# Gated DeltaNet layer on eight cores: a state chain of two products a tile, keys multiplied into the inverse ahead of it, and ScalarE's exponentials regrouped

### Which function is being tuned?

```python
h = rmsnorm(x, norm_in_w)
qkv, z_g, b_g, a_g, gate_b, gate_c, h_c, z_c = split(h @ w_in)
q, k, v = silu(causal_depthwise_conv(qkv, conv_qkv_w))   # k, q l2-normalised
beta = sigmoid(b_g);  g = cumsum(-exp(A_log) * softplus(a_g + dt_bias)) in a chunk
A = strict(k*beta @ k^T * decay);  attn_intra = causal(q @ k^T * decay)
u = (1 + A)^-1 (v*beta);  w = (1 + A)^-1 (k*beta*exp(g))
# over the chunks, for each head:
v_new = u_c - w_c @ S
o     = (q*exp(g)) @ S + attn_intra @ v_new
S     = S*exp(g_last) + (k*exp(g_last - g))^T @ v_new
o = rmsnorm(o, gdn_norm_w) * silu(z_g)
# beside it a short gated convolution gives y_c
out = rmsnorm(x + concat(o, y_c) @ w_out, final_norm_w)
```

### What was edited?

In the scan, a tile had three dependent products: K S, then W (V - exp(g) K S), then the update of S. Now the product Wk = -W exp(g) K of all four tiles is made once a unit, off the chain (four products, one copy by ScalarE; VectorE makes the scaled keys Kc), and a tile adds W V (needs no state) and Wk S in one PSUM bank, so that only two dependent products are left. VectorE's step `zt` is gone. The two banks of the scan are now one for each of the two products. Keys and queries have separate buffers (two and four deep). ScalarE's window of Ln and Exp, in which the roots of the output norm stood ahead of the decay matrix `Dm` and the decay row `Ec`, is split: `sk`'s Ln and `Dm`; `Ec` and `sk`'s Exp; and the roots (`roots`), which now write into `td` in place of `rn`. Nominal times move: the window from 25.0 to 23.4, the scan from 60.0 to 64.4; T stays 20 and a tile 5.

```diff
--- before.py
+++ after.py
@@ -25,13 +25,13 @@
 PROJ = {"k": 0.0, "q": 3.2, "v": 10.8}
 CONV = {"k": 6.4, "q": 8.6, "v": 17.6}
 Z_AT = 14.0
-TURN_K, GRAM, TURN_V = 11.0, 12.0, 26.5
-WINDOW = 25.0
+TURN_K, GRAM, TURN_V = 10.4, 12.0, 26.5
+WINDOW = 23.4
 SOLVE, BACK, SPREAD = 21.5, 37.5, 45.0
 WEIGHTS = 6.2
 INV = {"Q": 49.1, "QT": 49.7, "Q2": 52.1, "QU": 52.7, "Q2T": 54.7, "Q2W": 56.9, "Q4T": 57.5, "Q4W": 60.3}
-SCAN, TILE = 60.0, 5.0
-NORM_AT, OUT_AT = 81.9, 87.4
+KEYS_AT, SCAN, TILE = 62.2, 64.4, 5.0
+NORM_AT, ROOT_AT, OUT_AT = 83.6, 86.7, 88.3
 T_CONV = NU * T + 100.0
 T_OUT = T_CONV + 128 * 2.0 + 10.0
 
@@ -61,11 +61,12 @@
             uses.append((o + PROJ[s], o + PROJ[s] + 4.1, ("P" + s, n)))
             uses.append((o + CONV[s], o + CONV[s] + 3.2, ("C" + s, n)))
         uses.append((o + Z_AT, o + Z_AT + 4.2, ("Z", n)))
-        uses.append((o + TURN_K, o + TURN_K + 1.5, ("KT", n)))
+        uses.append((o + TURN_K, o + TURN_K + 2.2, ("KT", n)))
         uses.append((o + GRAM, o + GRAM + 3.4, ("G0", n)))
         uses.append((o + GRAM + 0.4, o + GRAM + 4.2, ("G1", n)))
         uses.append((o + TURN_V, o + TURN_V + 1.6, ("VT", n)))
         uses.append((o + NORM_AT, o + NORM_AT + 4.2, ("N", n)))
+        uses.append((o + KEYS_AT, o + KEYS_AT + 1.6, ("WK", n)))
         for i, at in INV.items():
             uses.append((o + at, o + at + 1.6, (i, n)))
     for m in range(32):
@@ -91,8 +92,7 @@
 
 def chain_use(k, j, i):
 
-    u = 12 * k + 3 * j + i
-    return 5 + u % 2, u // 2
+    return 5 + i, 4 * k + j
 
 
 class Count:
@@ -192,7 +192,9 @@
     g3 = sbe("g3", [128, 8, NT])
     gT = sbe("gT", [128, 128])
     esE.close()
-    kq = sbg("kq", [128, 4, 2, 512], F32R)
+    kq = sbg("kq", [128, 6, 512], F32R)
+    Kc = [sbg(f"Kc{i}", [128, 4, 128], F32R) for i in range(3)]
+    Wk = sbg("Wk", [128, 4, 128], F32R)
     Vs = sbg("Vs", [128, 3, 4, 128], F32R)
     AQ = sbg("AQ", [128, 4, 4, 128], F32R)
     Xoff = sbg("Xoff", [128, 2, 4, 128], F32R)
@@ -217,7 +219,6 @@
     tk = sbg("tk", [128, NT])
     pk = sbg("pk", [128, NT])
     sk = sbg("sk", [128, NT])
-    junk4 = sbg("junk4", [128, 4, 128], BF16)
     Xf = sbg("Xf", [128, 4, 128], F32R)
     Xb = [sbg(f"Xb{i}", [32, 16, 16]) for i in range(2)]
     tw = sbg("tw", [32, 16, 16])
@@ -226,13 +227,11 @@
     UV = sbg("UV", [128, 2, 4, 128], F32R)
     W = [sbg(f"W{i}", [128, 4, 128], F32R) for i in range(2)]
     Ks = [sbg(f"Ks{i}", [128, 4, 128], F32R) for i in range(4)]
-    zt = [sbg(f"zt{i}", [128, 128], F32R) for i in range(2)]
     yv = [sbg(f"yv{i}", [128, 128], F32R) for i in range(2)]
     Sst = [sbg(f"S{i}", [128, 128], F32R) for i in range(2)]
     o2 = sbg("o2", [128, 512], F32R)
     q2 = sbg("q2", [128, 512], F32R)
     og = sbg("og", [128, 512])
-    rn = sbg("rn", [128, 512])
 
 
     esG.close()
@@ -337,9 +336,9 @@
         if k % 4 == 0 and j == 0:
             h.wait_ge(s0_ok, k // 4 + 1)
         elif j:
-            wait_chain_read(h, k, j - 1, 2)
+            wait_chain_read(h, k, j - 1, 1)
         else:
-            wait_chain_read(h, k - 1, 3, 2)
+            wait_chain_read(h, k - 1, 3, 1)
 
     with nc.Block() as block:
 
@@ -457,7 +456,7 @@
                 if n % 4 == 0:
                     yield T * n + SCAN - 0.9
                     if n:
-                        wait_chain_read(pool, n - 1, 3, 2)
+                        wait_chain_read(pool, n - 1, 3, 1)
                     pool.memset(Sst[0][:].bitcast(F32), 0.0).then_inc(s0_ok, 1)
 
             def parts(n):
@@ -493,7 +492,7 @@
                 wait_read(pool, ("Cq", n))
                 if n >= 3:
                     pool.wait_ge(full[7], n - 2)
-                pool.tensor_tensor(out=qc[n % 3][:], in0=kq[:, n % 4, 1, :].bitcast(F32), in1=Ec[:],
+                pool.tensor_tensor(out=qc[n % 3][:], in0=kq[:, 2 + n % 4, :].bitcast(F32), in1=Ec[:],
                                    op=ALU.mult).then_inc(qc_ok, 1)
 
             for quarter in range(4):
@@ -608,13 +607,14 @@
                 yield from conv("v")
 
             def gram(n):
-                r = n % 4
+                r = n % 2
+                pair = slice(r, 3 + n % 4, 2 + n % 4 - r)
                 yield T * n + TURN_K
                 key = ("KT", n)
                 wait_read(pe, ("Ck", n))
                 wait_free(pe, key)
                 for j in range(4):
-                    i = pe.matmul(bank(key)[:, tok(j)], lhsT=kq[:, r, 0, tok(j)], rhs=identr[:], start=True, stop=True)
+                    i = pe.matmul(bank(key)[:, tok(j)], lhsT=kq[:, r, tok(j)], rhs=identr[:], start=True, stop=True)
                 filled(key, i)
                 for half in range(2):
                     yield T * n + GRAM + 0.4 * half
@@ -625,7 +625,7 @@
                     for jj in range(2):
                         j = tok(2 * half + jj)
                         i = pe.matmul(bank(key)[:, jj * 256:(jj + 1) * 256].rearrange("p (a n) -> p a n", a=2),
-                                      lhsT=kq[:, r, 0, j], rhs=kq[:, r, :, j], start=True, stop=True)
+                                      lhsT=kq[:, r, j], rhs=kq[:, pair, j], start=True, stop=True)
                     filled(key, i)
                 yield T * n + TURN_V
                 key = ("VT", n)
@@ -671,6 +671,9 @@
                 wait_read(pe, ("Q2W", n))
                 wait_read(pe, ("Q4T", n))
                 four("Q4W", Q4T, w)
+                yield T * n + KEYS_AT
+                wait_read(pe, ("Q4W", n))
+                four("WK", Kc[n % 3], w)
 
             def scan(n):
                 r = n % 4
@@ -678,24 +681,24 @@
                     t = 4 * r + j
                     s = Sst[t % 2]
                     at = T * n + SCAN + TILE * j
+                    yield at - 0.6
+                    b, _ = chain_use(n, j, 0)
+                    if j == 0:
+                        wait_read(pe, ("VT", n))
+                        wait_read(pe, ("Q4W", n))
+                    wait_chain_free(pe, n, j, 0)
+                    pe.matmul(PB[b][:, 0:128], lhsT=W[n % 2][:, j, :], rhs=Vs[:, n % 3, j, :], start=True, stop=False)
                     yield at
-                    b, _ = chain_use(n, j, 0)
+                    if j == 0:
+                        wait_read(pe, ("WK", n))
                     wait_state(pe, n, j)
-                    wait_chain_free(pe, n, j, 0)
-                    pe.matmul(PB[b][:, 0:128], lhsT=kq[:, r, 0, tok(j)], rhs=s[:], start=True, stop=True).then_inc(full[b], 1)
-                    yield at + 1.5
+                    pe.matmul(PB[b][:, 0:128], lhsT=Wk[:, j, :], rhs=s[:], start=False, stop=True).then_inc(full[b], 1)
+                    yield at + 2.2
                     b, _ = chain_use(n, j, 1)
                     wait_chain_read(pe, n, j, 0)
-                    if j == 0:
-                        wait_read(pe, ("Q4W", n))
                     wait_chain_free(pe, n, j, 1)
-                    pe.matmul(PB[b][:, 0:128], lhsT=W[n % 2][:, j, :], rhs=zt[j % 2][:], start=True, stop=True).then_inc(full[b], 1)
-                    yield at + 3.0
-                    b, _ = chain_use(n, j, 2)
-                    wait_chain_read(pe, n, j, 1)
-                    wait_chain_free(pe, n, j, 2)
                     pe.matmul(PB[b][:, 0:128], lhsT=Ks[r][:, j, :], rhs=yv[j % 2][:], start=True, stop=True).then_inc(full[b], 1)
-                    yield at + 3.3
+                    yield at + 2.5
                     if j == 0:
                         pe.wait_ge(qc_ok, n + 1)
                         if n:
@@ -799,6 +802,7 @@
 
             def project(n):
                 r = n % 4
+                k = n % 2
 
                 def shifted(s):
                     wait_full(act, ("P" + s, n))
@@ -812,15 +816,15 @@
                 shifted("q")
                 yield T * n + CONV["k"] + 2.3
                 wait_full(act, ("Ck", n))
-                if n >= 4:
-                    wait_chain_full(act, n - 4, 3, 0)
-                taken(("Ck", n), act.activation(out=kq[:, r, 0, :], in_=bank(("Ck", n))[:, :], func=AF.Silu))
+                if n >= 2:
+                    wait_full(act, ("G1", n - 2))
+                taken(("Ck", n), act.activation(out=kq[:, k, :], in_=bank(("Ck", n))[:, :], func=AF.Silu))
                 yield T * n + CONV["q"] + 2.3
                 wait_full(act, ("Cq", n))
                 if n >= 4:
                     act.wait_ge(qc_ok, n - 3)
                     act.wait_ge(q2_ok, n - 3)
-                taken(("Cq", n), act.activation(out=kq[:, r, 1, :], in_=bank(("Cq", n))[:, :], func=AF.Silu))
+                taken(("Cq", n), act.activation(out=kq[:, 2 + r, :], in_=bank(("Cq", n))[:, :], func=AF.Silu))
                 yield T * n + PROJ["v"] + 3.3
                 shifted("v")
                 yield T * n + Z_AT + 3.8
@@ -837,33 +841,34 @@
             def window(n):
 
 
+                yield T * n + WINDOW if n >= 0 else 12.0
                 h = slice(4 * (n % 4), 4 * (n % 4) + 4)
```

(100 more changed lines are left out.)

### What does the profiler show before the change?

How to read it: one execution, slowest core, us unless ns; L and a number is a source line. 1 busy time by engine, 2 the same in 40 slices (tenths; PEclk the granted TensorE clock), 3 DMA queues, 4 the chain that set the end, 5 groups by cost and what they waited for, 6 DMA issues and landing times.

```text
span 1212.5 us, 22804 instructions; the slowest of 8 cores (1188.6 to 1212.5 us)
## 1 busy us (share of the span) xinstructions
PE 1012.9 (84%) x5317; PEld 624.6 (52%) x5317; DVE 588.4 (49%) x1510; ACT 573.8 (47%) x1090; POOL 579.7 (48%) x1437
## 2 busy tenths in 40 slices
PE   1386888888888888888888888876859999999997
PEld 1244655555555556556655566565424444444443
DVE  2633455655655655654555555543413444433343
ACT  3644456557567566566566655643212222222222
POOL 1106666666666666666566665660324444440000
PEclk9997899999999999998899989975879999999999
DMA  9403122122122112122112211200682222202443
GB/s 211 143 30 51 33 47 48 35 47 49 34 47 51 42 38 51 42 39 49 33 42 44 44 32 45 43 18 2 136 142 35 36 36 35 36 1 85 159 139 122
DMA packets 74719, 71.22 MB, mean 59 GB/s; under 512 B 39744, under 2 KB 56928, under 8 KB 74592
## 3 DMA queue, kind: packets, MB, share of 16 engines
q1 hardware_dynamic: 54032, 48.75, 14.0%
q0 software_dynamic: 20560, 21.01, 12.0%
HBM read 71.80 MB, written 18.94 MB: 75 GB/s over the span
## 4 chain that ended last, share of the span: by engine, by line
PE 45%; DMA 16%; DVE 15%; issue 12%; ACT 6%; SPq 3%; POOL 1%; DVEq 1%; ACTq 0%; POOLq 0%
PE p_pb L729 16%; PE p_pb L744 9%; DMA s_Grow<-scr_g 7%; PE p_pb L645 5%; PE p_pb L580 4%; PE p_pb L593 3%; DVE s_Xf L1010 3%; DMA s_wbuf<-wsg 3%; PE p_pb L692 2%; DMA s_UVc<-scr_uv 2%; DVE s_junk L987 2%; DVE s_td L1032 2%; DVE s_zt L1072 2%; DMA scr_x<-s_Xf 2%; DVE s_UV L1044 1%
## 5 line engine op out<-in xcount | busy, mean ns | idle before, releaser
L729 PE MATMUL p_pb<-s_hT,s_wbuf 128*128 128x512 bf16 x1024 | 225.8, 384 | 13.0 <-DMA s_wbuf<-wsg 13.0
L580 PE MATMUL p_pb<-s_hT,s_wbuf 128*128 128x512 bf16 x768 | 236.5, 398 | 0.0
L481 POOL TENSOR_TENSOR s_tw<-s_Xb,s_UVb 32x15 f32<-32x15 f32 (+7 forms) x480 | 137.7, 287 | 100.4 <-DMA s_Xb<-scr_x 52.3
L484 POOL TENSOR_TENSOR s_UVb<-s_UVb,s_tw 32x15 f32<-32x15 f32 (+7 forms) x480 | 151.4, 315 | 69.9 <-POOL s_tw L481 1.7
L729 PEld LDWEIGHTS p_pb<-s_hT,s_wbuf 128*128 128x128 bf16 x1024 | 101.2, 99 | 137.7 <-issue 19.9
L882 ACT ACTIVATE s_yv<-p_pb,s_pk 128x128 fp32r<-128x128 f32 x128 | 47.7, 373 | 143.2 <-PE p_pb L692 142.9
L692 PE MATMUL p_pb<-s_zt,s_W 128*128 128x128 f32 x128 | 44.3, 346 | 84.6 <-DVE s_zt L1072 63.5
L525 POOL TENSOR_TENSOR s_acc<-s_Bsb,s_acc 128x512 f32<-128x512 f32 x32 | 40.5, 1265 | 128.9 <-DVE s_xp L1117 128.9
L692 PEld LDWEIGHTS p_pb<-s_zt,s_W 128*128 128x128 f32 x128 | 26.2, 205 | 124.6 <-issue 124.6
L580 PEld LDWEIGHTS p_pb<-s_hT,s_wbuf 128*128 128x128 bf16 x768 | 64.2, 100 | 50.0 <-issue 16.0
L1080 DVE SCALAR_TENSOR_TENSOR s_S<-s_S,s_egl,p_pb 128x128 fp32r<-128x128 f32 x128 | 44.3, 346 | 81.6 <-PE p_pb L697 75.7
(11 more groups left out here) (157 smaller groups left out, 2246.4 us busy)
## 6 DMA issues: line engine op xcount, KB each, us to landing
s_wbuf<-wsg POOLq DMA_DIRECT2D x64, 256.0 KB, 4.4
s_xt<-x SPq DMA_DIRECT2D x16, 512.0 KB, 9.6
s_Grow<-scr_g SPq DMA_DIRECT2D x32, 256.0 KB, 3.3
scr_x<-s_Xf SPq DMA_DIRECT2D x32, 256.0 KB, 2.0
s_xr<-x SPq DMA_DIRECT2D x16, 512.0 KB, 4.2
y<-s_yt SPq DMA_DIRECT2D x16, 512.0 KB, 2.9
s_wo<-wout POOLq DMA_DIRECT2D x4, 1024.0 KB, 24.7
s_Xb<-scr_x SPq DMA_DIRECT2D x128, 8.0 KB
```

The costliest lines, as they stand in the source:

```text
L481: own.up(pool.tensor_tensor(out=tw[:, 0:i, i:16], in0=x[:, 0:i, i:i + 1].to_broadcast([32, i, 16 - i]), in1=u[:, i:i + 1, i:16].to_broadca ...
L484: own.up(pool.tensor_tensor(out=u[:, 0:i, i:16], in0=u[:, 0:i, i:16], in1=tw[:, 0:i, i:16], op=ALU.subtract))
L580: i = pe.matmul(bank(key)[:, :], lhsT=w[:, c, col[s]:col[s] + 128], rhs=hT[:, c, blk(tb)], start=(c == 0), stop=(c == 7))
L729: i = pe.matmul(bank(key)[:, :], lhsT=wbuf[n % 2][:, ch, col:col + 128], rhs=hT[:, ch, blk(tb)], start=(ch == 0), stop=(ch == 7))
```

### How long did it take before?

| | before |
|---|---|
| median of three runs | 1206.95 us (1203.12 to 1215.04) |
| the profiled execution, its own time | 1214.07 us |
| its span, slowest core | 1212.5 us |
| spans of the eight cores | 1188.6 to 1212.5 us |
| busy PE / DVE / ACT / POOL | 1012.9 / 588.4 / 573.8 / 579.7 us |
| chain that ended last: PE / DMA / DVE / issue / ACT | 45 / 16 / 15 / 12 / 6 % |
| TensorE busy, granted clock, 350 to 450 us | 85.81 of 100 us, 1.00 |
| the same, 740 to 860 us (the units drain) | 94.26 of 120 us, 0.74 |

### What did the forecast say?

The prediction took a loop through ScalarE's window, the decay row's load, VectorE's Gram work and the scan to bound the kernel; 1.44 x 32 = 46 us and 2 us in the drain gave 1207 - 46 - 2 = 1159 us, range 1130 to 1196.

### Did it help?

Run time went down by 6.1%.

| | before | after |
|---|---|---|
| median | 1207.09 us (4 runs, 1203.12 to 1215.04) | 1132.44 us (4 runs, 1131.90 to 1139.07) |
| ratio to before | | 0.9386, 95% interval 0.9327 to 0.9446 |
| span of the profiled execution, slowest core (core 3 in both) | 1212.5 us | 1131.2 us |
| spans of the eight cores | 1188.6 to 1212.5 us | 1111.5 to 1131.2 us |
| TensorE busy | 1012.9 us | 978.7 us |

The change takes 74.7 us off. The forecast was 1159 us, with a range of 1130 to 1196: the time lies in the range, near its fast end, and the gain is half as large again as the 48 us forecast.

The account below looks back on a forecast made before the run.

Parts of the forecast that it names:

- The period is a loop through the decay row's load and VectorE's Gram work: Steady part: Ec, the decay row's 3.12 us load, VectorE's Gram work, the scan and ScalarE's next window bound the period.
- The roots and the queries' copy go behind Ec, which shortens the loop by 1.8 us: ScalarE's window: roots (0.58 + 0.63 us) and queries' copy no longer stand between table load and Ec, some 1.8 us.
- Each tile loses zt and its handovers: Scan: each tile loses VectorE's 0.343 us zt, with a handover on either side; four make 1.37 us of VectorE's time.
- TensorE's 19.3 us busy plus 0.6 stop it earlier; 21.0 us a period: Steady part: TensorE's busy time and GpSimd's serial solve limit the loop's fall of about 2.4 us, leaving 21.0 us a period.
- 22.44 us a period: Steady part before the change: time between two decay-row exponentials, 411.87 - 389.43, against a nominal 20 us; 32 periods are 718 us.
- The drain gains 2 us: Drain: the last scan is shorter by about 4 us and the new product costs back 2.
- The new products and the shared td could make a longer loop: Rival: keys product, its copy and shared td lengthen the loop, 0.6 us a period, 1226 us; slower by over 1%, chance 0.07.

### Why was the prediction right, and what it had wrong?

**The main cause.** The scan over the state had three dependent products a tile, with a VectorE step (`zt`, 0.34 us) between the first and the second. TensorE takes its instructions in a fixed order, so it stood idle 84.6 us ahead of the product that needs that step (63.5 for `zt`, 21.1 for the last step of the inverse) and 101.0 us ahead of the scan's three products together, in a kernel of 1207 us. With a VectorE copy put back into every tile of the full change, and TensorE's order as it was, the kernel went from 1132.4 back to 1174.1 us, and TensorE's wait for what follows the copy from 13.1 to 74.6 us. So 42 of the 75 us are a VectorE step and its handover on the serial path.

With the whole change of the scan and ScalarE's old window the kernel took 1157.1 us (ratio 0.962, 0.956 to 0.968), and the waits ahead of the scan were 17.4 us. These 49 us also hold what came with the missing step: one dependent product less, the scan's later place in the engines' orders, and the square of the queries made earlier. Their shares weren't separated, and the place does act on the waits: with three products, the new window and the scan at its later place TensorE waited 37.4 us ahead of the product with `zt`, in place of 76.8 with the new window alone. That kernel took 1254.0 us all the same, since a square for the output norm had come to stand behind ScalarE's window and TensorE waited 75.0 us for it.

**The rest of the gain, 25 us, comes only from both parts together.** The new window alone, on the three-product kernel, made it 1% slower (1217.7 us). On the two-product chain it gives 25 us (1157.1 to 1132.4). About 7 of these are the decay row's load: with a third buffer for it, the two-product chain took 1150.3 us. For the other 18 the traces show a wait that goes: TensorE waited 36.6 us for ScalarE's copy of the queries' projection with the two-product chain and the old window, and 1.8 us in the full change, where the table load begins straight behind the keys' copy, while ScalarE would else wait for the scan, and the time from the keys' copy to the queries' copy is 3.40 us in place of 4.26. But other waits grew meanwhile: all of TensorE's idle time fell by 10.1 us only (162.6 to 152.5), and its busy time by 14.0 (992.7 to 978.7), with the granted clock of 150 to 650 us at 0.95 and 0.98 on the two cores. How much of the 18 us is the wait and how much the clock stays open, and no run isolates either: two edits meant to do so moved other work into the same place (1206.5 and 1173.9 us). The cause of the 18 us is read from the trace, not shown.

**Step by step.**

- *"The period is a loop through the decay row's load and VectorE's Gram work."* Wrong as the main limit. The chain of waits of before did run through the load in each period looked at; with the load taken out by a third buffer, VectorE's waiting for it fell from 47.8 to 7.0 us and the time by 13 us only (1193.3 us, ratio 0.989); VectorE waited for the Gram product behind it instead, 22.1 us in place of 8.6. The chain names what came last, not how close the next thing is.
- *"The roots and the queries' copy go behind Ec, which shortens the loop by 1.8 us."* The order did change, and from the table load to `Ec` it is 1.69 us less. Alone it was worth nothing: the new window on the old chain took 1217.7 us, with TensorE's idle time unchanged (199.7 us) and its busy time 10 us longer, and the roots moved behind `Ec` alone 1226.5 us, since VectorE's `mixT` then waited for them (45.7 us against 14.7 in 300 us) and held up what stands behind it.
- *"Each tile loses zt and its handovers."* Right in kind, and this is the step that carried the result. It was priced by VectorE's 1.37 us a unit as a part of the loop; the whole change of the scan brought 49 / 32 = 1.5 us a unit with the product and copy that it adds already paid, and a VectorE step put back cost 1.3.
- *"TensorE's 19.3 us busy plus 0.6 stop it earlier; 21.0 us a period."* Wrong in its first part. In 150 to 650 us TensorE was busy for 427.5 us before and 452.1 us after; by the mean periods that is 19.4 us a unit before and 18.6 us after, with four products more; the same products show shorter times, those with the queries' copy a mean of 440 ns in place of 486. The inverse's small blocks, solved on GpSimd, do show as a new wait: TensorE idled 21.2 us ahead of the first product that needs them, in place of 8.2. The 21.0 us came from no sum; the terms gave 22.44 - 2.4 = 20.0. The measured period is 20.54 us.
- *"22.44 us a period."* One pair of rows. Over all units it is 22.74 us. Of the 68 us saved in the steady part the sum had 46; this accounts for some 9 and the lower period after for some 14.
- *"The drain gains 2 us."* It gained 7.9 us, and the start 7.4 us, for which the sum had nothing. Of the latter 2.5 us were already there ahead of the first unit, in a part that the change doesn't touch; of the rest, 3.3 us come from the order, in which the first `Ks` no longer stands behind the second `td`.
- *"The new products and the shared td could make a longer loop."* They didn't: in the whole kernel TensorE waited 1.2 us for the input of the keys' product, and VectorE 6.1 us for the decay row's load.

The range, 66 us wide, held the time because one of its two terms was read rightly: a serial step gone from under a fixed order. It was luck as well. The loop that was to set the period did not; more than half of the shortening was put down to the window, which alone gave nothing; and the terms that were too small (the period before and after, the start, the drain) all lay on one side. The size was low by 27 us.

Two behaviours show in these traces that a page of the Trainium skill states as well. TensorE's clock fell from 2.4 to 1.2 GHz within an idle stretch of 2.63 us, where the queries' copy stood ahead of the window. The Trainium skill, *TensorE: Matmul & The Clock Gate*, section *What's actually happening*, says that an idle array is let through 4 of 8 clock pulses, 1.2 GHz; the trace agrees with 0.50. And ScalarE's table load takes 1.28 us in every kernel here. The Trainium skill, *ScalarE: Activation LUTs*, section *What ACT_TABLE_LOAD costs*, gives 1283 ns for the load, which the trace bears out, and a drain of about 1380 ns more for a switch; here the step ahead of the load ends 0.02 us before it and the next begins 0.01 us behind it (396.66 + 0.59, 397.27 + 1.28, 398.56), so the switch cost 1.3 us and not 2.7.

### What carries over to other kernels?

In a software pipeline with a fixed order on every engine, a short step on the serial path can cost its whole time and more, however idle its own engine is: a 0.29 us VectorE step, four times a unit (1.2 us), cost 1.3 us a unit, though VectorE was busy for only 52% of the span. Sum TensorE's idle time by the product that it precedes (101.0 us ahead of the scan here) before following the chain that ended last; the chain gave a load whose removal was worth 13 us. Then sum it over all products: moving the scan halved one wait and made another of 75.0 us, and the new window on the old chain shifted waits without changing their sum. And judge a reordering on the kernel that it is meant for: the same window costs 11 us on the old chain and gives 25 us on the new one.

### What did the runs show of the hardware?

- TensorE's clock is a second cost of a stall. With the queries' copy ahead of the window TensorE idled from 413.4 to 416.0 us, and the granted clock was 0.50 from 415.0 to 421.9 us; the mean from 150 to 650 us was 0.88, against 0.98 before and after. That kernel lost all the 49 us of the two-product chain, and of the 49.5 us between the two profiled spans 34.3 are longer busy time and 15.2 idle time.
- TensorE's busy time is no sum of fixed durations: with 128 more products it was 978.7 us in place of 1012.9, at the same mean clock of 0.98 from 150 to 650 us. That the closer packing did it is likely, but no run isolates it.
- A ScalarE function switch took the 1.28 us of the load and no drain beside it.
